# Three more projections per layer in seven products instead of eight, and the next layer's S5 preparation in smaller steps (hybrid decoder trunk, one core)

## The chip, the cores and the metric

One Trainium2 chip, one of its cores. The metric is the device time of one launch in microseconds (us). Everything is fp32. A measurement of this kernel is a median of a few executions.

## The reference, cut to what matters

264 tokens (256 of a prompt, 8 single-token samples) go through two layers of width 1024. In each, one input projection feeds three branches: A (S5, complex diagonal state space), B (SSD, with a gate `z`) and C (retention). Their outputs are gated and summed, projected by `w_out`, and a squared-ReLU MLP follows:

```python
# per layer, xn = rmsnorm(h):
u, z, xbc, dt, q, k, v, g, gates = split(xn @ w_in)
A  = glu(gelu(s5(u)))                          # units u, s5a, s5b
yB = group_rmsnorm(ssd(xbc, dt) * silu(z))     # units x0, x1, z
B  = yB @ w_ssd_out                            # unit ssdo
C  = retention(q, k, v, g) @ w_ret_out         # units qk, v, g, reto
h += (sig(g0) * A + sig(g1) * B + sig(g2) * C) @ w_out    # unit wo
h += square(relu(rmsnorm(h) @ w_up)) @ w_down
```

## The kernel before

Activations lie transposed in SBUF, 1024 channels as 8 blocks of 128 partitions, 264 tokens in the free dimension. A **unit** is one 1024 x 1024 projection. There are 15 per layer, in the order of the list `UNITS`: u, x0, x1, qk, v, g, z, s5a, s5b, gate0, reto, gate2, gate1, ssdo, wo. SyncE loads the weights in chunks of 1 MB into a ring of four slots; a unit is four chunks, a chunk gives two blocks of 128 output channels. For each block TensorE makes 8 matmuls of 128x128 weights on 128x264 tokens (L629, two instructions of the trace per matmul, so 128 per unit) into one of four PSUM banks, and ScalarE (for u and wo VectorE) drains it.

The **MLP** has 32 chunks (16 up, 16 down) in another form, Strassen's with Winograd's sums. A chunk's weights are 2x2 quarters of 4 x 128x128, the tokens are 2x2 quarters too (channel halves by token halves, 132 tokens each); 7 products M1, M2, M6, M5, M7, M4, M3 of 4 matmuls with 132 tokens take the place of 8 (L957, 56 instructions of the trace per chunk). What they need around them: four weight sums per chunk, S1 and S2 on VectorE (`weight_sums`, L1665, L1668), S3 and S4 on GpSimd (L2279, L2283); token sums once per input (`up_token_sums`, L1686 to L1689, on VectorE; for the down half on GpSimd, L2292 to L2295); M1 copied out of PSUM by ScalarE (`keep_first`); and four additions of the rest to it on VectorE (`combine`, L2066 to L2074). M6 waits for S2, M7 for S3, M3 for S4, and M2, M5, M4 for the bank that the combination of the chunk before frees.

Every engine's order is written out by hand; what stands later on an engine waits behind what stands earlier. Around the units other work is put in by functions that run ahead of a given block (`before=`). Those that matter here:

- In unit z TensorE makes the second half of S5's Toeplitz blocks ahead of block 2 (`s5_toeplitz(1)`, L691) and of S5's outputs ahead of block 5 (`s5_outputs(1)`, L707 to L710, four banks Y1). ScalarE takes the latter apart (`keep_outputs(1)`, 20 copies through L998) and then frees these banks, for which the next work of TensorE, L735, waits.
- In unit gate1 TensorE sums squares for SSD's norm ahead of block 5 (`group_means`, L823), ScalarE takes the root ahead of its block 6 (`root_mean`, L1100), VectorE the reciprocal (L2034), GpSimd spreads it over partitions (L2241), VectorE scales the 8 blocks (L2038), and ssdo's first matmuls wait for them one by one.
- In gate0 the fill `sc` copies 16 rows of per-head numbers to all partitions through a table `expand` (L837, 8 matmuls with 128 columns of weights).
- In the MLP of layer 0 layer 1's S5 matrices are prepared: VectorE runs `powers` after chunk 8, `input_factors` after 9, and slices to chunk 24; TensorE `c_and_states` ahead of chunk 10 (L576 transposes, L581 products) and `s5_input_matrices` ahead of 13, 16, 19, 23 (L597); ScalarE copies for them (`keep_c_and_states`). After its chunk n VectorE does S1, S2 of n+2 only when the step of preparation at n is through, and ScalarE's `squared_relu(n)` waits for VectorE's combination of n:

```python
for n in range(UP_CHUNKS):            # ScalarE
    if n > 0:
        squared_relu(n - 1)
    at_chunk(n)                       # n == 10: keep_c_and_states()
    keep_first(n, O_HID + PAIR * n)
```

Of the kernel before, what the change touches and what calls it, by code (L numbers as in the profile page):

```python
# [44 lines left out]
C_COSQ, C_SINQ, C_COSK, C_SINK = 385, 649, 913, 1177  # L45
C_DECAY = 1441
C_CAUSAL = C_DECAY + RET_H * SCORE_W
C_EXPAND = C_CAUSAL + SCORE_W
C_WEND = C_EXPAND + NB * P
# [7 lines left out]
def constant_table():  # L57
# [15 lines left out]
    t[:, C_COSK:C_COSK + TOK] = cos * RET_N ** -0.5  # L73
    t[:, C_SINK:C_SINK + TOK] = sin * RET_N ** -0.5
# [7 lines left out]
    t[:, C_CAUSAL:C_CAUSAL + SCORE_W] = np.concatenate([causal, causal[:, :P]], 1)  # L82
    for m in range(NB):
        for h2 in range(2):
            t[2 * m + h2, C_EXPAND + m * P + h2 * 64:C_EXPAND + m * P + (h2 + 1) * 64] = 1.0
# [41 lines left out]
SB_W = max(O_SM + 2048, O_M + NB * TOK)  # L127
# [11 lines left out]
O_SUMS = O_XC  # L139
O_TUP = O_SUMS + 2 * 3 * 4 * P  # L140
O_SQB = O_TUP
O_TABLES = O_CONST + 388
O_THID = [[O_TABLES + (3 * r + i) * QUARTER for i in range(3)] for r in range(2)] + [
    [O_TABLES + 6 * QUARTER, O_SV + 4096, O_SV + 4096 + QUARTER], [O_XN + i * QUARTER for i in range(3)]]
# [4 lines left out]
def group_of(n):  # L149
    return n if n < UP_CHUNKS else UP_CHUNKS + (n - UP_CHUNKS) // RING  # L150


UNITS = ["u", "x0", "x1", "qk", "v", "g", "z", "s5a", "s5b", "gate0", "reto", "gate2", "gate1", "ssdo", "wo"]
BLOCKS_PER_LAYER = 8 * len(UNITS)
UP_CHUNKS, DN_CHUNKS = 16, 16
MLP_CHUNKS = UP_CHUNKS + DN_CHUNKS
MLP_GROUPS = UP_CHUNKS + DN_CHUNKS // RING
LOADS_PER_LAYER = len(UNITS) + MLP_CHUNKS // RING
DVE_UNITS = ["u", "wo"]
ACT_UNITS = [n for n in UNITS if n not in DVE_UNITS]  # L160


def block_at(lyr, name):
    return BLOCKS_PER_LAYER * lyr + 8 * UNITS.index(name)


def drained_at(lyr, name):
    own = DVE_UNITS if name in DVE_UNITS else ACT_UNITS
    return 8 * (len(own) * lyr + own.index(name))
# [28 lines left out]
for _l in range(DEPTH):  # L198
    for _n in mixer_fills(_l):
# [13 lines left out]
                 s12_ready=2 * MLP_CHUNKS, s34_ready=2 * MLP_CHUNKS, products=3 * MLP_GROUPS, m1_kept=MLP_GROUPS,  # L213
# [16 lines left out]
def build_trunk(nc, t):  # L230

    ctx = ExitStack()
    with ctx:
# [82 lines left out]
        def unit_drained(eng, lyr, name, n):  # L316

            eng.wait_ge(dve_drained if name in DVE_UNITS else act_drained, drained_at(lyr, name) + n)

# [118 lines left out]
        with nc.Block() as block:  # L438
# [69 lines left out]
            def _(pe):  # L508
# [93 lines left out]
                def mixer(lyr, with_prep):  # L602
# [1733 lines left out]
```

## Time and profile before

| | us |
|---|---|
| median of 3 runs | 1512.67 (1512.3 to 1512.79) |
| profiled execution | 1516.13, its span 1514.3 |
| busy in the span: TensorE, VectorE, ScalarE, GpSimd | 1483.1, 924.7, 457.8, 423.6 |

The profile is one execution of its own. Its time is 3.46 us above the median, and 1.83 us of it lie outside the span (before the first and after the last instruction). Busy shares are means over stages that differ, so the views by stretch and the instructions in order of time decide what each place is worth. TensorE's granted clock is 1.00 at full speed, 0.990 over the span.

### The profile page before, as it was taken

The page shows a single profiled execution, that of the slowest core. Times are in us where ns is not written, and L with a number is a line of the kernel's source. Part 1 is how long each engine was busy: PE and PEld are TensorE (multiplying, and loading weights), DVE is VectorE, ACT ScalarE, POOL GpSimd, SP SyncE. Part 2 cuts the span into 40 slices and gives each one's busy share as a digit, 9 for nine tenths or more (in the row PEclk, how much of TensorE's full clock was granted, in tenths as well). Part 3 has the DMA queues.
Part 4 walks back from the last instruction along what each step waited for, and adds up shares of the span by engine and source line. Part 5 has one row for each costly group of instructions (what it writes and reads, how often), then busy time and mean ns, then how long its engine had stood idle before and what let it go on. Part 6 is the DMA issues. An engine that isn't in the chain of part 4 may idle for free.

```text
span 1514.3 us, 23934 instructions
## 1 busy us (share of the span) xinstructions
PE 1483.1 (98%) x9302; PEld 1320.1 (87%) x9302; DVE 924.7 (61%) x2519; ACT 457.8 (30%) x1176; POOL 423.6 (28%) x456
## 2 busy tenths in 40 slices
PE   9999999999999999899999999999999999999997
PEld 7888888888778899799998888888887888999997
DVE  3968984595675246688536549618847742564434
ACT  2114444642343122210011352444524421222001
POOL 0002820021220026365420047000213200376642
PEclk9999999999999999899999999999999999999999
DMA  9533423496476459344464434234954844555541
GB/s 269 159 112 112 142 84 112 114 288 209 131 217 208 143 170 209 112 140 165 150 214 142 131 118 142 89 106 136 321 166 133 257 158 158 157 168 167 167 168 57
DMA packets 294453, 242.28 MB, mean 160 GB/s; under 512 B 31966, under 2 KB 292942, under 8 KB 293982
## 3 DMA queue, kind: packets, MB, share of 16 engines
q1 hardware_dynamic: 209392, 200.46, 42.0%
q10 hardware_dynamic: 84948, 40.29, 9.9%
q8 instruction: 74, 1.21, 0.3%
q14 instruction: 39, 0.32, 0.1%
HBM read 219.87 MB, written 21.12 MB: 159 GB/s over the span
## 4 chain that ended last, share of the span: by engine, by line
PE 80%; DVE 14%; ACT 2%; ACTq 1%; issue 1%; DMA 1%; POOL 0%; DVEq 0%
PE psum L629 46%; PE psum L957 24%; PE psum L653 2%; ACT arena L998 2%; PE psum L708 1%; PE psum L710 1%; DVE arena L1767 1%; PE psum L597 1%; PE psum L707 1%; DVE arena L1849 1%; PE psum L873 1%; DVE arena L1718 1%; DVE arena L1650 1%; DVE arena L1639 1%; PE psum L691 1%
## 5 line engine op out<-in xcount | busy, mean ns | idle before, releaser
L629 PE MATMUL psum<-arena 128*128 128x264 f32 x3840 | 872.9, 387 | 2.0 <-ACT arena L998 2.0
L629 PEld LDWEIGHTS psum<-arena 128*128 128x128 f32 x3840 | 725.9, 190 | 134.8 <-ACT arena L998 3.3
L957 PE MATMUL psum<-arena 128*128 128x132 f32 x3584 | 409.1, 276 | 0.2 <-ACT arena L998 0.2
L957 PEld LDWEIGHTS psum<-arena 128*128 128x128 f32 x3584 | 408.0, 190 | 0.5 <-issue 0.3
L998 ACT ACTIVATE arena<-psum 128x264 f32<-128x264 f32 (+13 forms) x532 | 202.2, 403 | 542.3 <-PE psum L629 260.6
L2279 POOL TENSOR_TENSOR arena<-arena 128x512 f32<-128x512 f32 x64 | 110.8, 1731 | 276.1 <-DVE arena L1665 276.1
L998 ACT ACTIVATE arena<-arena 128x128 f32<-128x128 f32 (+2 forms) x297 | 107.4, 436 | 112.1 <-DVE arena L2046 45.7
L2234 POOL PARTITION_BROADCAST arena<-arena x32 | 43.1, 1348 | 306.0 <-DMA arena<-sample_rows 204.5
L1849 DVE SCALAR_TENSOR_TENSOR arena<-arena 128x128 f32<-128x128 f32 x256 | 84.6, 402 | 21.5 <-ACT arena L998 19.7
L1665 DVE TENSOR_TENSOR arena<-arena 128x512 f32<-128x512 f32 x64 | 53.4, 835 | 51.8 <-PE psum L957 51.4
L2283 POOL TENSOR_TENSOR arena<-arena 128x512 f32<-128x512 f32 x64 | 83.6, 1306 | 0.0
L2210 POOL TENSOR_TENSOR arena<-arena 128x128 f32<-128x128 f32 x64 | 34.1, 533 | 175.7 <-DVE arena L1757 170.8
L1001 ACT ACTIVATE arena<-psum 128x264 f32<-128x264 f32 x96 | 37.2, 392 | 111.0 <-PE psum L629 101.8
L1442 ACT ACTIVATE arena<-arena 128x528 f32<-128x528 f32 x32 | 20.7, 646 | 158.1 <-DVE arena L2074 158.1
L1853 DVE CUSTOM_DVE_ANT_0 arena<-arena 128x128 f32<-128x128 f32 x256 | 57.0, 290 | 1.1
L1668 DVE TENSOR_TENSOR arena<-arena 128x512 f32<-128x512 f32 x64 | 54.2, 846 | 2.2
L2264 POOL TENSOR_TENSOR arena<-arena 128x384 f32<-128x384 f32 x32 | 31.6, 1009 | 79.9 <-ACT arena L1365 79.9
L1767 DVE SCALAR_TENSOR_TENSOR arena<-arena 128x288 f32<-128x288 f32 x96 | 50.9, 530 | 3.4
L1863 DVE SCALAR_TENSOR_TENSOR arena<-arena 128x264 f32<-128x264 f32 x16 | 7.9, 491 | 66.4 <-ACTq L1194 66.3
L2066 DVE TENSOR_TENSOR arena<-arena,psum 128x264 f32<-128x264 f32 x40 | 17.1, 429 | 49.9 <-PE psum L957 40.8
L2241 POOL PARTITION_BROADCAST arena<-arena x16 | 12.1, 756 | 104.1 <-DVE arena L2034 85.0
L2070 DVE TENSOR_TENSOR arena<-arena,psum 128x264 f32<-128x264 f32 x40 | 17.2, 431 | 37.6 <-PE psum L957 37.2
(268 smaller groups left out, 1360.3 us busy)
## 6 DMA issues: line engine op xcount, KB each, us to landing
arena<-in_w_in SPq DMA_DIRECT2D x80, 1024.0 KB, 5.2
arena<-in_w_mlp_up SPq DMA_DIRECT2D x32, 1024.0 KB, 5.4
arena<-in_w_mlp_down SPq DMA_DIRECT2D x32, 1024.0 KB, 5.1
arena<-in_w_s_out SPq DMA_DIRECT2D x16, 1024.0 KB, 5.6
arena<-in_state_ret ACTq DMA_DIRECT2D x16, 512.0 KB, 7.3
out_new_ret_s<-arena ACTq DMA_DIRECT2D x16, 512.0 KB, 7.6
arena<-in_state_ssd ACTq DMA_DIRECT2D x16, 512.0 KB, 5.2
arena<-in_w_ret_out SPq DMA_DIRECT2D x8, 1024.0 KB, 5.2
```

The source lines that it names most:

```text
L629: mm = pe.matmul(banks[b % 4][:, 0:TOK], ring[:, c, k, (b % 2) * P:(b % 2) * P + P], rhs[:, k, :], start=(k == 0), stop=(k == 7))
L957: mm = pe.matmul(product(i), left[:, k, :], right[:, k, :], start=opens and k == 0 and (up or i in OPENS_BANK), stop=closes and k == 3 and ...
L998: return nc.scalar.activation(out, in_, ACT.Copy, scale=scale)
L1001: return nc.scalar.activation(out, in_, ACT.Tanh, scale=scale)
L1665: V.tensor_tensor(place[:, 0, :, :], quad(n % RING, 1, 0), quad(n % RING, 1, 1), ALU.add)\
L1668: V.tensor_tensor(place[:, 1, :, :], place[:, 0, :, :], quad(n % RING, 0, 0), ALU.subtract)\
L1767: ins = V.scalar_tensor_tensor(y, xc[:, k, tap:tap + CONV_OUT], prm[:, wt:wt + 1], y, ALU.mult, ALU.add)
L1849: chain.step(V.scalar_tensor_tensor(st, st, factor(blk, b), outer[:, b % 2, blk, :], ALU.mult, ALU.add))
L1853: ins = V.tensor_tensor_reduce(outer[:, b % 2, blk, :], dec[place][:, blk, :], spread_of(n)[:, queries + blk // 2, :], 1.0, 0.0, ALU.mult, ...
L2234: G.partition_broadcast(spread_of(n).rearrange("p k n -> p (k n)"), arena[32 * q:32 * q + 1, o:o + NB * P]).then_inc(s["spread"], 1)
L2279: G.tensor_tensor(quad(n % RING, 1, 0), quad(n % RING, 0, 0), quad(n % RING, 1, 0), ALU.subtract)\
L2283: G.tensor_tensor(place[:, 2, :, :], quad(n % RING, 0, 1), place[:, 1, :, :], ALU.subtract)\
```

## The change

- **z, ssdo and wo** of both layers take the MLP's form (`fast_chunk`, now L589). A generic pass (`count_uses`) works out which bank, slot and semaphore value each chunk waits for. For z GpSimd makes the token sums after block 3 of x1; VectorE makes S1, S2, keeps M1 and combines, GpSimd S3, S4; ScalarE's tanh then runs on pairs of blocks. For ssdo VectorE makes all four weight sums, and the token sums in two halves between the scalings; the first chunk runs by halves of k. VectorE combines, gates a pair (528 wide), adds it to the sum of the branches and makes wo's token sums. For wo VectorE makes S1, S2, GpSimd S3, S4.
- In z the Toeplitz blocks come after the first three products of chunk 0, S5's outputs after three products of chunk 2.
- `group_means("sn")` ahead of block 4 of gate1.
- `powers` in four parts after chunks 7 to 10, `input_factors` after 11, slices on from 12 to 27; `s5_input_matrices` ahead of 15, 19, 23, 27; ScalarE's copies at chunk 10 ahead of `squared_relu(9)`.
- `sc` without the table: 16 matmuls with 64 columns, the weights one column of the identity read 64 times. Tables for cosine and sine of the keys go (ScalarE scales the copies), the causal mask is 128 wide, tables are loaded once.

```diff
+FAST = [{"z", "ssdo", "wo"}, {"z", "ssdo", "wo"}]
...
-                    def in_z(b):
-                        if b == 2:
-                            s5_toeplitz(1)
-                        elif b == 5:
-                            s5_outputs(1)
-                    unit("z", xn, before=in_z)
...
+                            if c == 0 and i == M6:
+                                layer_wait(pe, lyr, "t_xn_ready", 1)
+                            elif c == 0 and i == M5:
+                                s5_toeplitz(1)
+                            elif c == 2 and i == M5:
+                                s5_outputs(1)
...
+                    for c in range(RING):
+                        fast_chunk((lyr, "z", c), xn, tokens(t_x), before=in_z(c))
...
-                        mm = pe.matmul(o[:, 96 + 17 * b:96 + 17 * b + 17], expand[0:HEADS, b, :], dts[:, DT_RHS, 0:17],
-                                       start=True, stop=True)
+                        for h2 in range(2):
+                            hd = 2 * b + h2
+                            mm = pe.matmul(o[64 * h2:64 * h2 + 64, 96 + 17 * b:96 + 17 * b + 17],
+                                           ident[0:HEADS, hd:hd + 1].to_broadcast([HEADS, HEAD_DIM]), dts[:, DT_RHS, 0:17],
+                                           start=True, stop=True)
...
-                    unit("gate1", xn, before=lambda b: group_means("sn") if b == 5 else None)
-                    unit("ssdo", xc[:, :, 0:TOK], ready="ssd_norm")
-                    unit("wo", m_, ready="merged")
+
+                    unit("gate1", xn, before=lambda b: group_means("sn") if b == 4 else None)
+
+                    def first_ssdo(i, k):
+                        if i in (M1, M2):
+                            pe.wait_ge(s["ssd_norm"], 2 * k + i + 1)
+                        elif i == M6 and k % 2 == 0:
+                            layer_wait(pe, lyr, "t_xc_ready", k // 2 + 1)
...
                     for n in range(UP_CHUNKS):
-                        if n > 0:
+                        if n > 0 and n != 10:
                             squared_relu(n - 1)
                         at_chunk(n)
-                        keep_first(n, O_HID + PAIR * n)
+                        if n == 10:
+                            squared_relu(n - 1)
+                        keep_first(GROUP[lyr, "mlp", n], O_HID + PAIR * n)
...
+                    filled(dve, "K1")
+                    for c in range(RING):
+                        q, at = GROUP[lyr, "z", c], O_ZG + PAIR * c
+                        keep_first(q, at)
+                        fold_first(q, at)
+                        if c < 2:
+                            gelu_argument(2 * c)
+                        fold_middle(q, at)
+                        if c < 2:
+                            gelu_argument(2 * c + 1)
+                        fold_last(q, CHUNK[lyr, "z", c], at)
+                        if c < 2:
+                            weight_sums((lyr, "z", c + 2))
...
+                    for c in range(RING):
+                        q, at = GROUP[lyr, "ssdo", c], O_U + PAIR * c
+                        combine(q, CHUNK[lyr, "ssdo", c], at)
+                        if c < 2:
+                            weight_sums((lyr, "ssdo", c + 2))
+                            other_sums((lyr, "ssdo", c + 2))
+                        unit_drained(dve, lyr, "gate1", 2 * c + 2)
+                        dve.wait_ge(combined, 3 * q + 3)
+                        chain.link(V.scalar_tensor_tensor(pair_at(O_U, c), pair_at(O_QK, c), 1.0, pair_at(O_U, c), ALU.add, ALU.mult))
+                        for k in (2 * c, 2 * c + 1):
+                            V.tensor_tensor(m_[:, k, :], m_[:, k, :], u[:, k, :], ALU.add).then_inc(s["merged"], 1)
+                        if c % 2:
+                            layer_wait(dve, lyr, "merged", 2 * c + 2)
+                            token_sums(m_, t_m, c // 2, s["t_m_ready"])
+                        if c >= 2:
+                            weight_sums((lyr, "wo", c - 2))
...
-                        elif n == 8:
-                            powers()
-                        elif n == 9:
+                        elif 7 <= n < 11:
+                            powers(n - 7)
+                        elif n == 11:
                             input_factors()
```

Three places show how instructions move. First TensorE in unit z of layer 0, around the Toeplitz blocks (L691, now L749); `e_ready` is VectorE's output matrices for S5. Before:

```order
L629 MATMUL psum<-arena 128x264 [waits act_drained]
L629 MATMUL psum<-arena 128x264 x7
L691 MATMUL psum<-arena 32x128 [waits bank_drained0,e_ready]
L691 MATMUL psum<-arena 32x128 x31
L629 MATMUL psum<-arena 128x264 [waits act_drained,w_landed1]
L629 MATMUL psum<-arena 128x264 x7
```

and in the change, from the first product of z:

```order
L589 MATMUL psum<-arena 128x132 [waits act_drained,w_landed0]
L589 MATMUL psum<-arena 128x132 x3
L589 MATMUL psum<-arena 128x132 [waits act_drained]
L589 MATMUL psum<-arena 128x132 x3
L589 MATMUL psum<-arena 128x132 [waits t_xn_ready,s2_ready]
L589 MATMUL psum<-arena 128x132 x3
L749 MATMUL psum<-arena 32x128 [waits bank_drained0,e_ready,act_drained]
L749 MATMUL psum<-arena 32x128 x31
L589 MATMUL psum<-arena 128x132 x4
L589 MATMUL psum<-arena 128x132 [waits s3_ready]
```

The Toeplitz blocks came after two blocks of z and now come after three products. Second, VectorE from the end of the sums of squares for SSD's norm to ssdo. Before:

```order
L2027 TENSOR_TENSOR arena<-arena 128x264 [waits dve_step]
L2031 TENSOR_TENSOR arena<-arena 128x264 [waits ssdsq_0]
L2034 RECIPROCAL arena<-arena 128x264 [waits bank_drained0]
L2038 SCALAR_TENSOR_TENSOR arena<-arena 128x264 [waits rms_spread]
L2038 SCALAR_TENSOR_TENSOR arena<-arena 128x264
```

and in the change, from the second pair of the first chunk's weight sums (L1763, L1765) on; L1815 to L1818 are token sums:

```order
L1763 TENSOR_TENSOR arena<-arena 128x4x128 [waits s4_ready]
L1765 TENSOR_TENSOR arena<-arena 128x512 [waits s2_ready]
L2191 RECIPROCAL arena<-arena 128x264 [waits bank_drained0]
L2195 SCALAR_TENSOR_TENSOR arena<-arena 128x264 [waits rms_spread]
L2195 SCALAR_TENSOR_TENSOR arena<-arena 128x264
L2195 SCALAR_TENSOR_TENSOR arena<-arena 128x264 [waits rms_spread]
L2195 SCALAR_TENSOR_TENSOR arena<-arena 128x264
L1815 TENSOR_TENSOR arena<-arena 128x264 [waits ssd_norm_0]
L1816 TENSOR_TENSOR arena<-arena 128x264 [waits dve_step]
L1817 TENSOR_TENSOR arena<-arena 128x264
L1818 TENSOR_TENSOR arena<-arena 128x264 [waits dve_step]
L2195 SCALAR_TENSOR_TENSOR arena<-arena 128x264 [waits rms_spread]
```

Four weight sums now stand ahead of the reciprocal, and four token sums between the fourth and the fifth scaling (and four more after the eighth). Third, ScalarE at chunk 10 of layer 0's MLP. Before, `squared_relu(9)` (L1442, L1443) stands ahead of the copies of `keep_c_and_states` (64x256 and the like):

```order
L998 ACTIVATE arena<-psum 128x132 [waits products]
L1442 ACTIVATE arena<-arena 128x528 [waits combined]
L1443 ACTIVATE arena<-arena 128x528 [waits act_step]
L998 ACTIVATE arena<-psum 64x256 [waits bank_filled2]
L998 ACTIVATE arena<-psum 64x256
L998 ACTIVATE arena<-psum 64x256 [waits bank_filled3]
```

and in the change (L1514, L1515), where the last of these copies are shown:

```order
L1059 ACTIVATE arena<-psum 64x256
L1059 ACTIVATE arena<-psum 128x512 [waits bank_filled2]
L1059 ACTIVATE arena<-psum 128x384 [waits bank_filled3]
L1514 ACTIVATE arena<-arena 128x528 [waits combined]
L1515 ACTIVATE arena<-arena 128x528 [waits act_step]
L1059 ACTIVATE arena<-psum 128x132 [waits products]
```

The copies moved ahead of the wait for VectorE's combination of chunk 9.

## Rows read from the trace of the kernel before

**Rows 1.** The page: busy time by engine, and the chain that ended last, by line

```profile
PE 1483.1 (98%) x9302; PEld 1320.1 (87%) x9302; DVE 924.7 (61%) x2519; ACT 457.8 (30%) x1176; POOL 423.6 (28%) x456
PE psum L629 46%; PE psum L957 24%; PE psum L653 2%; ACT arena L998 2%; PE psum L708 1%; PE psum L710 1%; DVE arena L1767 1%; PE psum L597 1%; PE psum L707 1%; DVE arena L1849 1%; PE psum L873 1%; DVE arena L1718 1%; DVE arena L1650 1%; DVE arena L1639 1%; PE psum L691 1%
```

**Rows 2.** Busy time by stretch: length, PE, PEld, DVE, ACT, POOL, granted clock, DMA

```profile
600.00:640.00 40.00, 32.89 (x262) 32.30 (x261) 26.47 (x93) 11.37 (x25) 17.19 (x12) 0.83 0.45 112
1360.00:1400.00 40.00, 40.00 (x357) 40.00 (x356) 19.71 (x38) 9.04 (x20) 27.75 (x20) 1.00 0.54 179
```

**Rows 3.** The chain: start, us, what; one whole unit, and four MLP chunks

```profile
911.63 28.61 PE psum L629 x128
...
696.38 25.24 PE psum L957 x224
```

**Rows 4.** Order of time, z of layer 0: PE, ACT; bracket: idle before, and releaser

```profile
241.79 1.96 PE L691 MATMUL psum<-arena 128*32 128x128 f32 x64
...
265.77 10.91 PE L629 MATMUL psum<-arena 128*128 128x264 f32 x48
276.86 0.63 PE L735 MATMUL psum<-arena 128*128 128x128 f32 x4 [0.18 <-ACTq L1194]
...
266.07 10.61 ACT L998 ACTIVATE arena<-psum 32x32 f32<-32x32 f32 x20 [10.69 <-PE psum L710]
```

**Rows 5.** Order of time from gate1 to the end of wo, layer 0: PE, DVE

```profile
481.51 68.08 PE L629 MATMUL psum<-arena 128*128 128x264 f32 x304
549.43 3.73 PE L807 MATMUL psum<-arena 128*128 128x128 f32 x32
...
487.61 1.80 DVE L2034 RECIPROCAL arena<-arena 128x264 f32<-128x264 f32 x1 [12.24 <-ACT arena L1100]
490.21 3.81 DVE L2038 SCALAR_TENSOR_TENSOR arena<-arena 128x264 f32<-128x264 f32 x8 [0.79 <-POOL arena L2241]
```

**Rows 6.** Order of time on DVE, layer 0: a weight sum, token sums, a combination

```profile
542.83 0.68 DVE L1665 TENSOR_TENSOR arena<-arena 128x512 f32<-128x512 f32 x1
...
550.65 0.44 DVE L1686 TENSOR_TENSOR arena<-arena 128x264 f32<-128x264 f32 x1 [0.58 <-ACT arena L998]
...
551.93 0.43 DVE L1689 TENSOR_TENSOR arena<-arena 128x264 f32<-128x264 f32 x1
...
597.40 0.43 DVE L2066 TENSOR_TENSOR arena<-arena,psum 128x264 f32<-128x264 f32 x1 [1.27 <-ACT arena L998]
```

**Rows 7.** Order of time, layer 0's MLP at chunk 10 and later: PE, ACT, DVE

```profile
626.70 1.08 PE L581 MATMUL psum<-arena 128*128 128x128 f32 x4 [7.11 <-ACT arena L998]
...
629.54 22.12 PE L957 MATMUL psum<-arena 128*128 128x132 f32 x168
...
694.41 1.97 PE L597 MATMUL psum<-arena 128*128 128x128 f32 x16 [0.74 <-DVE arena L1639]
...
624.58 0.65 ACT L1442 ACTIVATE arena<-arena 128x528 f32<-128x528 f32 x1 [10.99 <-DVE arena L2074]
...
611.99 0.19 DVE L1581 TENSOR_TENSOR arena<-arena 128x32 f32<-128x32 f32 x1
...
621.52 0.69 DVE L1665 TENSOR_TENSOR arena<-arena 128x512 f32<-128x512 f32 x1
```

**Rows 8.** Order of time, fill `sc` (L837), and products with 64 weight columns (L875)

```profile
383.04 1.93 PE L837 MATMUL psum<-arena 16*128 16x17 f32 x16
...
428.07 0.40 PE L875 MATMUL psum<-arena 128*64 128x128 f32 x4
```

**Rows 9.** Order of time, DVE and POOL side by side in layer 0's MLP

```profile
680.02 0.28 DVE L1631 TENSOR_TENSOR arena<-arena 128x128 f32<-128x128 f32 x1
680.22 1.41 DVE L1632 TENSOR_TENSOR arena<-arena 128x128 f32<-128x128 f32 x1
...
686.73 1.79 POOL L2279 TENSOR_TENSOR arena<-arena 128x512 f32<-128x512 f32 x1 [0.96 <-DVE arena L1665]
688.47 1.33 POOL L2283 TENSOR_TENSOR arena<-arena 128x512 f32<-128x512 f32 x1
...
597.22 1.27 POOL L2283 TENSOR_TENSOR arena<-arena 128x512 f32<-128x512 f32 x1
```

**Rows 10.** Order of time on PE: the work behind an idle time of 2.14 us

```profile
68.17 3.01 PE L597 MATMUL psum<-arena 128*128 128x128 f32 x16 [2.14 <-DVE arena L1639]
```

More of the change, by code:

```diff
@@ L81, in constant_table @@
             t[:, C_WEND + tb * RET_H + h] = gamma ** (SEQ - 1 - tb * P - row)
[L82 to L85, printed above, removed]
+    t[:, C_CAUSAL:C_CAUSAL + P] = causal[:, :P]
     t[:, C_EPS] = EPS
@@ L138 @@
 OPENS_BANK, CLOSES_BANK = (M1, M2, M5, M4), (M1, M6, M7, M3)
[L139 to L144, printed above, removed]
+O_SQB = O_TX
+O_THID = [[O_XC + (3 * r + i) * QUARTER for i in range(3)] for r in range(2)] + [
+    [O_XC + 6 * QUARTER, O_XC + 7 * QUARTER, O_SV + 4096], [O_XN + i * QUARTER for i in range(3)]]
@@ L544, in prep, with tokens @@
+                def tokens(t):
+                    return [t[:, i, :, :] for i in range(4)]
                 def prep(lyr):
@@ L891, in mixer, with first_wo @@
                     unit("gate2", xn)
-                    unit("gate1", xn, before=lambda b: group_means("sn") if b == 5 else None)
-                    unit("ssdo", xc[:, :, 0:TOK], ready="ssd_norm")
-                    unit("wo", m_, ready="merged")
+                    unit("gate1", xn, before=lambda b: group_means("sn") if b == 4 else None)
[5 more added lines that the diff above has]
+                    for c in range(RING):
+                        fast_chunk((lyr, "ssdo", c), xc[:, 0:NB, 0:TOK], tokens(t_xc), before=first_ssdo if c == 0 else None,
+                                   by_halves=c == 0)
+                    def first_wo(i, k):
+                        if i in (M1, M2):
+                            layer_wait(pe, lyr, "merged", 2 * k + i + 1)
+                        elif i == M6 and k % 2 == 0:
+                            layer_wait(pe, lyr, "t_m_ready", k // 2 + 1)
+                    for c in range(RING):
+                        fast_chunk((lyr, "wo", c), m_, tokens(t_m), before=first_wo if c == 0 else None,
+                                   by_halves=c == 0)
                     drained(pe, "sb1")
@@ L965, in final_transposes @@
+                        fast_chunk((lyr, "mlp", n), rhs, tokens(t_x) if up else t_hid[r] + [token_quad(rhs, 0, 1)],
+                                   by_halves=n == 0, opens=up or r == 0, closes=up or r == RING - 1, alone=up, before=first_use)
                 def final_transposes(ready):
@@ L1617, in powers @@
                         chain.wait()
+                    def powers(part):
+                        if part in (0, None):
+                            first_power()
+                        if part in (1, None):
+                            for e_, a_, b_ in ((2, 1, 1), (3, 2, 1), (4, 2, 2)):
+                                product_power(e_, a_, b_)
+                        if part in (2, None):
+                            eighth_power()
+                        if part in (3, None):
+                            quotients()
                     def input_factors():
@@ new lines, in fold_middle, with fold_last @@
+                def fold_middle(q, at):
+                    low, mid, high, middle = parts(at)
+                    dve.wait_ge(combined, 3 * q + 1)
+                    dve.wait_ge(products, 3 * q + 3)
+                    chain.link(V.tensor_tensor(middle, wide_half(high), product_pair(2), ALU.add))
+                    V.tensor_tensor(high, mid, product(M5), ALU.add).then_inc(combined, 1)
+                def fold_last(q, n, at):
+                    low, mid, high, middle = parts(at)
+                    dve.wait_ge(combined, 3 * q + 2)
+                    dve.wait_ge(chunk_done, n + 1)
+                    V.tensor_tensor(middle, middle, product_pair(3), ALU.add).then_inc(combined, 1)
@@ L2248, in layer @@
                     pool.wait_ge(s["newst_ready"], 1)
+                    for c in range(RING):
+                        weight_sums((lyr, "z", c))
                     pool.wait_ge(s["rows_in"], PER_LAYER["rows_in"] * lyr + 32)
```

520 lines of the change are left out of this document (289 added, 231 removed).

## The prediction

> **What bounds the kernel now.** I read the page first. TensorE is busy 98% of the span, and its two lines of dense products are 46% and 24% of the chain that ended last [rows 1]. Then the busy time by stretch, to see whether that 98% is one limit everywhere. From 1360 to 1400 us TensorE works 40.00 of 40 us at granted clock 1.00, VectorE 19.7 and GpSimd 27.8; from 600 to 640 us TensorE works 32.89, and the granted clock is 0.83 [rows 2]. So two things can be had: fewer TensorE instructions in the full stretches, and one hole in the MLP of layer 0. Last I read the order of instructions at z, at the end of the mixer and at that hole, since there the change moves work [rows 4, 5, 7].
>
> **z, ssdo, wo: what is removed.** A unit of 128 instructions with 264 tokens took 28.61 us, four MLP chunks with 224 instructions of 132 tokens took 25.24 us [rows 3]. So a block is 3.58, a chunk 6.31, an instruction of the short form 0.113, and a unit in the new form saves 3.37 if nothing waits: 20.2 us for six units. What comes off, unit by unit:
>
> *z.* TensorE's next work after z, L735, waits until ScalarE has freed the banks Y1. Before, ScalarE's 20 copies took 10.61 us from the end of the Y fills, TensorE had 10.91 of blocks beside them, and the wait was 0.18; from the end of the fills (265.77) to L735 (276.86) it is 11.09 [rows 4]. In the change ScalarE's copies are the same, but TensorE has only 4 products and a chunk left, 4/7 x 6.31 + 6.31 = 9.92, so it waits some 1.17. The gain is therefore what lies ahead of the fills: five blocks (17.88) become two chunks and three products (15.32), with the same Toeplitz blocks between; 2.56 per layer, **5.1 in all**. ScalarE's tanh on pairs and VectorE's S1, S2, M1 copy and combination lie beside TensorE: per chunk two sums at 0.68, a copy and three or four additions at 0.43 [rows 6] make 3.5 of 6.31, and where the first four GELU arguments come in (two per chunk, three operations of 264 columns each, 0.44 by the nearest row [rows 6]) about 6.1, just under. GpSimd's S3, S4 cost 1.79 and 1.33 [rows 9]. Its token sums of xn come in x1, long ahead of z. I cost them at nothing; without that cover four operations of GpSimd's 1.33 [rows 9] would cost 5.3.
>
> *ssdo.* VectorE is asked for more here than anywhere. The four weight sums of chunk 0 (4 x 0.68 = 2.7) lie ahead of the reciprocal, in 12.24 us of idle time [rows 5]: nothing. But M6 of the first chunk waits for token sums that did not exist. Gate1 ends near 492.2 (481.51 and three blocks), M1 and M2 of the first half of k are 8 instructions, 0.9, so M6 is due at 493.1. VectorE begins to scale at 490.21, four scalings take half of 3.81, four token sums 1.71 (550.65 to 552.36) [rows 5, 6]: 493.8, a wait of 0.7. The second half is there after another 1.9 + 1.71, at 497.4; TensorE asks for it 3.15 + 0.7 + 0.9 after 492.2, near 497.0: 0.4 to 0.5. Together 1.2. Then VectorE's load per chunk: four weight sums 2.7, combination 1.7 (four at 0.43 at most), gate of a pair 0.7 (nearest row: 512 wide, 0.68) and two additions 0.86: 6.0 in chunk 0, with token sums for wo 7.7 in chunk 1, then 4.6 and 6.4. Against 6.31 it falls behind in chunk 1 by 1.4, of which chunk 3's M2 (which waits for the bank that chunk 2's first addition frees) sees some 0.9. ssdo and wo together save 6.74 per layer less 2.1; **9.3 in all**. At the end of wo the MLP's first chunk needs an addition (0.43), the pair (0.7), two copies (0.53 each by rows 4) and token sums (1.71), 3.9 in all, but the state products L807 (3.73 [rows 5]) and half a chunk (3.15) lie between: nothing.
>
> **The hole in the MLP.** TensorE waited 7.11 us at L581 for ScalarE's copies [rows 7]. ScalarE was not busy: it had stood 10.99 us in `squared_relu(9)` waiting for VectorE's combination of chunk 9, which stood behind `powers` (611.99 to 621.5) and the weight sums after it [rows 7]. Behind the hole 168 instructions took 22.12 us, where 168 x 0.113 = 18.94, at a lowered clock [rows 2, 7]; 3.18 more. The change removes both links: the copies no longer stand behind the squares, and `powers` comes in four parts of about 2 to 3.5 us, beside which VectorE's 3.1 per chunk fits into 6.31. What stays is TensorE's own round through ScalarE, about one copy, 0.53 (10.61 for 20) [rows 4]. The wait of 0.74 at L597 [rows 7] goes too, since slices end two chunks ahead of use. 7.11 + 3.18 + 0.74 - 0.53 = **10.5**.
>
> **`sc`.** 16 instructions took 1.93 [rows 8], 0.12 each; now 32 with 64 columns of weights. At best half each, no change; at worst the same each, 1.93 more per layer. The nearest row with 64 columns shows 0.10 each with 128 tokens [rows 8], so 1.27 more; with 17 tokens it can hardly be dearer, and I take 1.0, **-2.0 in all**. The Trainium skill (TensorE: Matmul & The Clock Gate, section LDWEIGHTS (loading the stationary operand)) says that a weight load's time goes by its columns, P/1.2 ns; for 64 that is 53 ns, an estimate by which these 32 would cost no more than before and the sum would be 2.0 better. No row here separates this from the number of tokens.
>
> The tables that go, the scale in ScalarE's copies, the mask in two pieces and `group_means` one block earlier lie beside TensorE (`root_mean` stays ahead of block 6): nothing.
>
> **Sum.** 5.1 + 9.3 + 10.5 - 2.0 = 22.9. The profiled execution took 1516.13 and would take 1493.2; the median lies 3.46 under it, so I forecast **1489.8**.
>
> **Rivals.**
> *(1) The hole stays.* If VectorE's four parts still push chunk 9's combination behind, or TensorE's wait at L581 hangs on something else than ScalarE's order, the 10.5 go: 1500.3. For it: the 7.11 are put down to ScalarE, and beside GpSimd one of VectorE's operations can take 1.41 [rows 9], which would stretch a part of `powers`. Against it: ScalarE's copies now wait for TensorE alone.
> *(2) Slower: VectorE and GpSimd in each other's way.* Beside GpSimd's additions VectorE's 128-wide operation with two SBUF inputs took 1.41 instead of 0.28 [rows 9]. In z and wo, 16 chunks, GpSimd's S3 and S4 (3.1 a chunk) run beside VectorE's chain of 3.5 to 6.2. If each chunk's chain waits both out, it is 6.6 to 9.3 against 6.31, and TensorE, which waits for M2's bank, loses up to 3 per chunk: 48, and with waits over 2 us also clock (behind 2.14 of idle time 16 instructions took 3.01 [rows 10] where 1.97 is usual [rows 7]). The change gives nothing from 22.9/16 = 1.4 per chunk on; with 3 it comes to 1489.8 + 48 = 1537.8. Against it: the MLP's chunks with the same four sums ran 25.24 for four without a gap [rows 3], and a combination, which reads PSUM, took 0.43 with GpSimd's 1.27 at work beside it [rows 6, 9]; only S1, S2 and the arguments can be held. The Trainium skill (SBUF — State Buffer, section Who interferes with whom) speaks for this rival: a VectorE instruction with two SBUF inputs contends with a GpSimd one that reads SBUF, and one fully blocks. Rows 9 agree (1.41 for 0.28), and for operands in PSUM the rule names no contention, as the 0.43 shows.
> *(3) No new waits.* If VectorE holds pace in ssdo, `sc` is free and z gives its whole 3.37, another 4.2 + 2.0 + 1.6 are gained: 1482.0.
> *(4) No change.* The hole stays, and waits of (2)'s kind, 0.8 per chunk over 16, eat the 12.4 that are left: within 3 us of before.
>
> **How the numbers follow.** Forecast 0.60; (1) 0.20, (3) 0.12, (2) 0.05, (4) 0.03. The likeliest is 1489.8. The range takes in (3) below, 1482, and (1) above with `sc` at its dear end, 1502. A measurement tells 0.2%, 3 us, from no change: faster 0.92, same 0.03, slower 0.05.
>
> **What would show it.** Right: a z unit's dense products of about 25 us, L735 waiting some 1.2 for ScalarE, one wait of 0.5 to 1 at the first M6 of ssdo, TensorE full at clock 1.00 from 600 to 640 us, no wait over 1 us at the products behind c_and_states. Wrong: a wait for VectorE's combination in every chunk of z or wo (rival 2); a wait of several us left between chunks 9 and 11 (rival 1); the granted clock falling in ssdo, for then waits of about 1 us cost more than their own length.

## The result, and the profile after

The median went from 1512.67 to **1502.87 us** (3 runs, 1502.06 to 1503.1); the ratio is 0.9929 with a 95% interval of 0.9915 to 0.9942. Measured again beside two experiments it was 1502.46, ratio 0.9923 [0.9908, 0.9939]. So the change is faster by about 10 us, where 22.9 was forecast, and the time lies just past the upper end of the range, 1502.0.

The page of the changed kernel, busy time and the chain by line; L687 are the units in blocks, L589 all chunks of seven products:

```profile
PE 1461.2 (97%) x9910; PEld 1323.3 (88%) x9910; DVE 1040.6 (69%) x2711; ACT 451.1 (30%) x1152; POOL 484.9 (32%) x494
PE psum L687 35%; PE psum L589 31%; PE psum L711 2%; ACT arena L1059 2%; PE psum L766 1%; DVE arena L1741 1%; PE psum L768 1%; DVE arena L1903 1%; DVE arena L1730 1%; PE psum L765 1%; DVE arena L1729 1%; PE psum L655 1%; DVE arena L1987 1%; DVE arena L1722 1%; PE psum L941 1%
```

Against [rows 1] TensorE is busy 21.9 us less, but the span fell by 13.0 only (1514.3 to 1501.3): 8.9 us came back as idle time (busy time also holds what a lowered clock adds). The view of the waits on TensorE says for whom (line that waits, releaser: us in all, times, longest):

```profile
PE psum L589 <- DVE arena L1757: 6.0, 4, 2.5
PE psum L589 <- DVE arena L1785: 3.8, 1, 3.8
PE psum L687 <- ACT arena L1059: 3.8, 2, 2.2
...
PE psum L793 <- ACTq L1261: 2.1, 2, 1.1
PE psum L589 <- DVE arena L1818: 1.8, 2, 0.9
```

The first two are in layer 0's MLP, in order of time on TensorE (a row here also ends where the stretch asked for ends, so that its count of instructions says nothing of the next wait):

```profile
609.49 0.60 PE L639 MATMUL psum<-arena 128*128 128x128 f32 x4
...
641.41 3.89 PE L589 MATMUL psum<-arena 128*128 128x132 f32 x16 [3.78 <-DVE arena L1785]
...
674.60 0.61 PE L589 MATMUL psum<-arena 128*128 128x132 f32 x3 [2.54 <-DVE arena L1757]
...
696.93 8.23 PE L589 MATMUL psum<-arena 128*128 128x132 f32 x67 [1.37 <-DVE arena L1757]
...
726.47 8.80 PE L589 MATMUL psum<-arena 128*128 128x132 f32 x72 [1.84 <-DVE arena L1757]
...
754.40 10.77 PE L589 MATMUL psum<-arena 128*128 128x132 f32 x93 [0.24 <-DVE arena L1757]
```

The hole of 7.11 us at the products of `c_and_states` [rows 7] is gone: L639 (before L581) waits for nothing. In its place stand five waits for VectorE, 9.77 us in all. Busy time by stretch shows them as well as the clock:

```profile
600.00:640.00 40.00, 37.62 (x339) 37.19 (x337) 34.17 (x91) 11.21 (x25) 23.49 (x17) 1.00 0.48 150
640.00:680.00 40.00, 36.05 (x296) 35.85 (x297) 33.60 (x65) 4.32 (x8) 21.83 (x15) 0.92 0.34 116
```

From 600 to 640 TensorE works 37.62 instead of 32.89 [rows 2], and from 640 on the granted clock is 0.92: behind the wait of 3.78, 16 instructions took 3.89 us, where 16 x 0.113 = 1.80.

By stages, each from a step of TensorE to the next in the two profiles:

| stage | before | after | gained | forecast |
|---|---|---|---|---|
| start to the first Toeplitz blocks (no dense unit changed) | 192.65 | 189.91 | 2.74 | 0 |
| layer 0, from there to L735 / L793 behind z | 84.21 | 81.77 | 2.44 | 2.56 |
| on to the wait's end in s5a | 36.85 | 37.65 | -0.80 | 0 |
| `sc` and what follows, to gate1's sums of squares | 98.29 | 97.54 | 0.75 | -1.0 |
| on to the MLP's first chunk (ssdo, wo) | 72.07 | 67.18 | 4.89 | 4.64 |
| MLP | 226.98 | 228.67 | -1.69 | 10.5 |
| layer 1, to L735 / L793 | 244.40 | 241.59 | 2.81 | 2.56 |
| on to the wait's end in s5a | 37.07 | 38.33 | -1.26 | 0 |
| s5a to `sc` | 68.93 | 70.61 | -1.68 | 0 |
| `sc` to gate1's sums | 98.29 | 97.52 | 0.77 | -1.0 |
| on to the MLP | 72.07 | 67.18 | 4.89 | 4.64 |
| MLP | 205.12 | 205.35 | -0.23 | 0 |

For gate1's sums one block (3.58) is added to the time after, and taken from the stage behind it, since they moved ahead by one. The forecast had nothing for the 2.74 of the first row, and they are not shown to be the change's: some 1 us comes from the work behind a wait of 2.13 (before 2.14 [rows 10]), where 16 instructions now took 1.97 us, not 3.01; the other 1.8 lie ahead of that wait, whose end falls anywhere from 65.36 to 68.07 us in the profiles of the changed kernel and its variants (68.17 before). Of layer 1's 2.81, 0.35 lie ahead of its first Toeplitz blocks and 2.46 behind them. Without the first row 10.3 of the 13.0 are left, which is the size of the median's 9.8.

### The profile page after: what moved, and what is told of

The parts are those of the page before. It is cut to its first block, busy times and chain, and to the rows that moved or that the text cites. A ratio compares the mean times of both kernels' runs of the same rounds, so it can differ in the third digit from the quotient of the medians.

```text
span 1501.3 us, 25480 instructions
## 1 busy us (share of the span) xinstructions
PE 1461.2 (97%) x9910; PEld 1323.3 (88%) x9910; DVE 1040.6 (69%) x2711; ACT 451.1 (30%) x1152; POOL 484.9 (32%) x494
## 4 chain that ended last, share of the span: by engine, by line
PE 76%; DVE 17%; ACT 2%; ACTq 2%; issue 1%; POOL 0%; DMA 0%; DVEq 0%; POOLq 0%
PE psum L687 35%; PE psum L589 31%; PE psum L711 2%; ACT arena L1059 2%; PE psum L766 1%; DVE arena L1741 1%; PE psum L768 1%; DVE arena L1903 1%; DVE arena L1730 1%; PE psum L765 1%; DVE arena L1729 1%; PE psum L655 1%; DVE arena L1987 1%; DVE arena L1722 1%; PE psum L941 1%
## 5 line engine op out<-in xcount | busy, mean ns | idle before, releaser
L687 PE MATMUL psum<-arena 128*128 128x264 f32 x3072 | 700.4, 387 | 3.8 <-ACT arena L1059 3.8
L687 PEld LDWEIGHTS psum<-arena 128*128 128x128 f32 x3072 | 580.7, 190 | 110.2 <-ACT arena L1059 5.0
L589 PE MATMUL psum<-arena 128*128 128x132 f32 x4928 | 565.7, 276 | 12.1 <-DVE arena L1757 6.0
L589 PEld LDWEIGHTS psum<-arena 128*128 128x128 f32 x4928 | 561.7, 190 | 15.4 <-DVE arena L1757 7.4
L1059 ACT ACTIVATE arena<-psum 128x264 f32<-128x264 f32 (+15 forms) x516 | 194.4, 399 | 567.2 <-PE psum L589 242.6
L2355 POOL TENSOR_TENSOR arena<-arena 128x512 f32<-128x512 f32 x80 | 139.5, 1743 | 357.9 <-DVE arena L1755 357.9
L2357 POOL TENSOR_TENSOR arena<-arena 128x512 f32<-128x512 f32 x80 | 106.9, 1337 | 0.0
L1755 DVE TENSOR_TENSOR arena<-arena 128x512 f32<-128x512 f32 x88 | 71.5, 812 | 43.4 <-PE psum L589 41.1
L1793 DVE TENSOR_TENSOR arena<-arena,psum 128x264 f32<-128x264 f32 x64 | 27.5, 430 | 65.8 <-PE psum L589 65.0
L1757 DVE TENSOR_TENSOR arena<-arena 128x512 f32<-128x512 f32 x88 | 70.9, 806 | 3.0
L1062 ACT ACTIVATE arena<-psum 128x264 f32<-128x264 f32 x80 | 30.8, 391 | 113.5 <-PE psum L687 103.1
L1514 ACT ACTIVATE arena<-arena 128x528 f32<-128x528 f32 x32 | 20.7, 646 | 144.6 <-DVE arena L1801 144.6
L1801 DVE TENSOR_TENSOR arena<-arena,psum 128x264 f32<-128x264 f32 x64 | 27.6, 431 | 47.2 <-PE psum L589 46.4
L1903 DVE SCALAR_TENSOR_TENSOR arena<-arena 128x288 f32<-128x288 f32 x96 | 55.5, 579 | 3.4
L1785 DVE TENSOR_TENSOR arena<-arena,psum 128x264 f32<-128x264 f32 x64 | 27.3, 427 | 43.7 <-PE psum L589 38.5
```

Of the source, the lines that this page charges most:

```text
L589: mm = pe.matmul(product(i), left[:, k, :], right[:, k, :], start=opens and k == 0 and (single or i in OPENS_BANK), stop=closes and k == 3 ...
L687: mm = pe.matmul(banks[b % 4][:, 0:TOK], ring[:, c, k, (b % 2) * P:(b % 2) * P + P], rhs[:, k, :], start=(k == 0), stop=(k == 7))
L1059: return nc.scalar.activation(out, in_, ACT.Copy, scale=scale)
L1755: V.tensor_tensor(place[:, 0, :, :], quad(c, 1, 0), quad(c, 1, 1), ALU.add).then_inc(s1_ready, 1)
L1757: V.tensor_tensor(place[:, 1, :, :], place[:, 0, :, :], quad(c, 0, 0), ALU.subtract).then_inc(s2_ready, 1)
L1903: ins = V.scalar_tensor_tensor(y, xc[:, k, tap:tap + CONV_OUT], prm[:, wt:wt + 1], y, ALU.mult, ALU.add)
```

## Where VectorE loses the time

In order of time on VectorE and GpSimd, the slice operations of the S5 preparation after chunk 12, which stand ahead of the first addition of chunk 13:

```profile
631.33 1.02 DVE L1722 TENSOR_TENSOR arena<-arena 128x128 f32<-128x128 f32 x1
632.27 1.40 DVE L1723 TENSOR_TENSOR arena<-arena 128x128 f32<-128x128 f32 x1
...
636.55 1.53 DVE L1730 TENSOR_TENSOR arena<-arena 128x256 f32<-128x256 f32 x1
...
640.93 0.42 DVE L1785 TENSOR_TENSOR arena<-arena,psum 128x264 f32<-128x264 f32 x1
...
632.16 1.37 POOL L2459 TENSOR_TENSOR arena<-arena 128x528 f32<-128x528 f32 x1
...
636.43 1.37 POOL L2462 TENSOR_TENSOR arena<-arena 128x528 f32<-128x528 f32 x1
```

From 632.2 to 637.8 GpSimd makes the hidden token sums that follow its weight sums of chunk 13. Beside them four of five slice operations take 1.4 to 1.5 us instead of 0.28 to 0.43; the six behind 637.8 take 0.28 to 0.43 each. TensorE waits 3.78 us for L1785 (the first addition). The Trainium skill (SBUF — State Buffer, section Who interferes with whom) says that a VectorE instruction with two SBUF inputs contends with a GpSimd one that reads SBUF; 1.40 for 0.28 agrees, and the additions with a PSUM input keep 0.42. The longest of the four waits for L1757 (the weight sum S2), 2.54 at 674.60, has the same cause by the trace, though no run moved these sums: from 662.8 to 671.7 GpSimd makes weight sums and the next hidden token sums, and the slice operations beside them, from 663.39 on, take 1.37 to 1.52, six of seven. The other three have another place:

```profile
691.47 2.48 DVE L1741 TENSOR_TENSOR arena<-psum,arena 128x512 f32<-128x512 f32 x4
693.87 0.28 DVE L1722 TENSOR_TENSOR arena<-arena 128x128 f32<-128x128 f32 x1
...
696.19 0.69 DVE L1757 TENSOR_TENSOR arena<-arena 128x512 f32<-128x512 f32 x1
```

Chunk 19 ends a group of down chunks. VectorE has the group's combination and sums of squares to do, and the change puts the copy back (`keep_slice`, 2.48) and a slice on the same chunk, ahead of the next weight sums. S2 ends at 696.88, TensorE goes on at 696.93. Chunks 23 and 27 do the same (1.84 and 0.24).

## The experiments

All are edits of the changed kernel. Times are medians of several runs; the kernel before ran beside them (1512.93, 1514.75 and 1513.87 in the three groups e1 to e5, e6 to e9, and the rest). The changed kernel ran again only in the last group (as a1), so for e1 to e9 the differences to it go by its first median, 1502.87; by the ratios to the kernel before (0.9929 for the changed kernel) they come out the same within 2 us.

**e1: the S5 preparation as before.**

```diff
-                        elif 7 <= n < 11:
-                            powers(n - 7)
+                        elif n == 8:
+                            powers(None)
...
-                            elif n in (15, 19, 23, 27):
-                                s5_input_matrices((15, 19, 23, 27).index(n))
+                            elif n in (13, 16, 19, 23):
+                                s5_input_matrices((13, 16, 19, 23).index(n))
```

> The changed kernel with the S5 preparation of layer 0's MLP put back as it was (powers in one piece after chunk 8, slices after 10 to 24, input matrices ahead of 13, 16, 19, 23, ScalarE's copies behind squared_relu(9)); z, ssdo, wo stay as changed. Theory A (the small steps only moved the loss: waits of 9.8 us and some 3 us at a lowered clock in place of 7.1, 1.2 and 3.2): the time is the changed kernel's within 3 us, 1500 to 1504, with the 7 us hole at the products of c_and_states back. Theory B (the small steps are worth what the prediction said, and the loss lies in z, ssdo and wo): 10 us slower, about 1513.

Measured: 1499.59 us, ratio 0.9909 [0.9891, 0.9928]. In its order of time on TensorE the hole is back:

```profile
620.43 1.09 PE L639 MATMUL psum<-arena 128*128 128x128 f32 x4 [6.62 <-ACT arena L1059]
```

and still it is 3 us faster than the changed kernel (the intervals just overlap). The small steps as a whole gain nothing; theory B falls, and the rest of the change alone gives some 13 us.

**e2: the slices elsewhere.**

```diff
-                        elif n in (15, 19, 23, 27):
+                        elif n in (17, 21, 25, 29):
...
-                        elif n in (16, 20, 24):
+                        elif n in (18, 22, 26):
...
-                        elif n in (17, 21, 25):
+                        elif n in (20, 24, 28):
```

> The changed kernel with only the slices put elsewhere: none after chunks 12 and 16 (beside which GpSimd makes the hidden token sums), none on the chunks that end a group of down chunks; slices after 13, 14, then 17, 18, 20 and so on to 28, input matrices ahead of 17, 21, 25, 29. Theory A (the waits come from where the slices stand): the waits of 3.8, 2.5, 1.4 and 1.8 us for VectorE in the MLP go, 10 to 13 us faster than the changed kernel, about 1491. Theory B (VectorE has too much to do in the MLP wherever the slices stand): the waits move, within 4 us of the changed kernel.

Measured: 1503.72 us, ratio 0.9934 [0.9915, 0.9953]: no gain, as theory B has it. The four waits for S2 went, and the one of 3.78 became 1.42, but three new ones came, as this row of TensorE's order of time:

```profile
723.19 1.97 PE L655 MATMUL psum<-arena 128*128 128x128 f32 x16 [3.42 <-DVE arena L1730]
```

I had put the last slice on the chunk that follows a group's end, and there VectorE is still at that group's combination: its trace has the sum of the pair at 714.02 and the slice from 719.27 to 723.14, while TensorE wants it at 719.8. (Two of that slice's operations also took 1.36 and 1.38.) So the room depends on the chunk's place in its group; e6 uses that.

**e3: GpSimd's hidden token sums two chunks later.**

```diff
-                        if n in (5, 9, 13, 17):
-                            hidden_token_sums((n - 5) // 4)
+                        if n in (5, 9, 15, 17):
+                            hidden_token_sums((n - 5 + (n == 15) * -2) // 4)
```

> The changed kernel with one thing moved on GpSimd: the hidden token sums that follow its sums of chunk 13 follow those of chunk 15, where VectorE has no slice beside them. VectorE's order is untouched. Theory A (the wait of 3.8 us for the first addition of chunk 13 comes from VectorE's slice operations standing still beside GpSimd, 1.4 us each instead of 0.28): the wait falls under 1 us and the time by 4 to 7 us. Theory B (the slices are too long for that chunk by themselves): the wait stays over 3 us, the time the same.

Measured: 1497.38 us, ratio 0.9892 [0.9877, 0.9906], 5 us faster. The same slice operations on VectorE, in order of time:

```profile
632.22 1.03 DVE L1722 TENSOR_TENSOR arena<-arena 128x128 f32<-128x128 f32 x1
633.17 0.28 DVE L1723 TENSOR_TENSOR arena<-arena 128x128 f32<-128x128 f32 x1
...
635.83 0.42 DVE L1730 TENSOR_TENSOR arena<-arena 128x256 f32<-128x256 f32 x1
```

Twelve of them end after 4.0 us instead of 8.4, and the wait for L1785 is gone. This is theory A: nothing was changed on VectorE. The wait for L1757 beside the next hidden sums, which were not moved, stays (2.99).

**e5: ScalarE's copies behind `squared_relu(9)` again.**

```diff
-                        if n > 0 and n != 10:
+                        if n > 0:
                             squared_relu(n - 1)
                         at_chunk(n)
-                        if n == 10:
-                            squared_relu(n - 1)
```

> The changed kernel with ScalarE's copies for c_and_states put back behind squared_relu(9), all else as changed (powers in four parts). Theory A (both the order on ScalarE and the length of powers made the hole): TensorE waits 3 to 4 us at the products of c_and_states, the time is 3 to 7 us longer. Theory B (powers in one piece was all of it): no wait over 1 us there, the same time.

Measured: 1510.96 us, ratio 0.9985 [0.9974, 0.9996], 8 us slower, a little more than theory A's 3 to 7. The hole stands at half its length:

```profile
613.68 1.09 PE L639 MATMUL psum<-arena 128*128 128x128 f32 x4 [3.50 <-ACT arena L1059]
```

So the order on ScalarE is needed: with the old order `powers` in parts leaves 3.50 of the 6.62 in e1, and the new order takes the rest. Whether the new order would do it alone, with `powers` in one piece, was not tried. Its one profile is its fastest execution (1508.12, span 1506.3), so part of the 8 us is not seen there.

**e6: the slices placed by the chunk's place in its group.**

```diff
+                        elif n == 13:
+                            slice_part(0, 0)
+                            slice_part(0, 1)
+                        elif n in (14, 15):
+                            slice_part(0, n - 12)
+                        elif n in (17, 21, 25, 29):
...
+                        elif n in (18, 22, 26):
+                            for r in range(1, LIFT):
+                                slice_part((n - 14) // 4, r)
```

> The changed kernel with only the slices of the S5 preparation placed by what e2 showed: the first four after chunks 13, 13, 14, 15; from then on the copy back and one slice after 17, 21, 25 (29: the copy alone) and three slices after 18, 22, 26, none on a chunk that ends a group or follows one (there VectorE still has the group's combination to do); input matrices ahead of 17, 21, 25, 29. Theory A (place decides, and VectorE has room enough): no wait over 1 us for VectorE in layer 0's MLP, 9 to 13 us faster than the changed kernel, 1490 to 1494. Theory B (VectorE is too full in this MLP): waits of 5 us and more in sum, 1498 or more.

Measured: 1489.83 us, ratio 0.9836 [0.9818, 0.9854], 13 us faster than the changed kernel: theory A, but for one wait for VectorE over 1 us that is left in this MLP:

```profile
648.73 11.45 PE L589 MATMUL psum<-arena 128*128 128x132 f32 x99 [1.42 <-DVE arena L1785]
```

**e7: z as before, and the slices as in the change.**

```diff
-FAST = [{"z", "ssdo", "wo"}, {"z", "ssdo", "wo"}]
+FAST = [{"ssdo", "wo"}, {"ssdo", "wo"}]
...
+                    unit("z", xn, before=in_z)
```

> The changed kernel with z in both layers as before (eight blocks of eight matmuls, no token sums of xn, no weight sums for z). Theory A (z gives its forecast 2.6 us per layer): 4 to 6 us slower than the changed kernel, about 1508. Theory B (what z gives is taken back at the wait of s5a for ScalarE, because that chain starts from the same point and has its own length): 0 to 2 us slower, with waits of 0.7 to 1.0 us at s5a in place of 1.6 to 2.2.

Measured: 1507.19 us, ratio 0.9945 [0.9924, 0.9966]. By the medians that is 4 to 5 us slower, by the ratios 2.4 us with overlapping intervals, so the times alone decide nothing. The waits are those of theory B. Order of time on TensorE, layer 0:

```profile
275.80 0.63 PE L793 MATMUL psum<-arena 128*128 128x128 f32 x4 [0.18 <-ACTq L1253]
...
312.66 2.72 PE L687 MATMUL psum<-arena 128*128 128x264 f32 x11 [0.75 <-ACT arena L1051]
```

and of the changed kernel, both layers:

```profile
271.68 0.63 PE L793 MATMUL psum<-arena 128*128 128x128 f32 x4 [1.06 <-ACTq L1261]
...
309.33 2.95 PE L687 MATMUL psum<-arena 128*128 128x264 f32 x12 [1.55 <-ACT arena L1059]
...
1051.58 13.79 PE L687 MATMUL psum<-arena 128*128 128x264 f32 x53 [2.22 <-ACT arena L1059]
```

From the first Toeplitz blocks to L793 the changed kernel takes 81.77 us, e7 84.21; from there to the end of the wait in s5a 37.65 against 36.86, so 0.79 of the 2.44 is given back. In layer 1 the 2.22 of idle time are followed by 53 instructions in 13.79 us, where they take 11.85 at full clock (53 x 0.2235).

Theory B's reason does not hold, though: the chain starts at L793 in both kernels, so it moved ahead together with z. In both its six state stores begin 14.74 or 14.75 us after L793. What differs is the time of one issue, here in layer 0 (ACTq is ScalarE's issue of DMAs), the changed kernel first:

```profile
288.74 1.29 ACTq L1338 DMA_DIRECT2D out_new_s_im_p<-arena  x1
...
292.86 0.47 ACTq L1330 DMA_DIRECT2D out_new_s_im_p<-arena  x1
```

That is 0.82 longer, for the 0.79 that s5a begins later behind L793; in layer 1 another issue took 2.06 instead of 0.47, 1.59 longer, for 38.33 against 36.75, 1.58.

**e8: ScalarE issues the state stores later.**

```diff
-                    store_s5_states()
                     act.wait_ge(s["rows_out"], PER_LAYER["rows_out"] * (lyr + 1))
...
                     nc.scalar.activation(dts[:, DT_E, :], dts[:, DT_E, :], ACT.Exp, scale=-1.0).then_inc(s["dt_exp"], 1)
+                    store_s5_states()
```

> The changed kernel with ScalarE's issue of the stores of the new S5 states (six DMAs, 3.5 to 4.8 us of issue) moved behind its exponential of the time steps, for which VectorE's chain to the sample tokens waits. Theory A (s5a's wait for ScalarE, 1.55 and 2.22 us, is the length of that chain, in which the issues stand): the waits at s5a fall under 0.5 us, 2 to 5 us faster than the changed kernel. Theory B (something else sets that wait, the spreading on GpSimd or the states' loads): they stay within 0.5 us of 1.6 and 2.2, the same time.

Measured: 1497.95 us, ratio 0.9894 [0.9875, 0.9912], some 5 us faster: theory A. Changed kernel, ScalarE in layer 1:

```profile
1028.86 2.06 ACTq L1338 DMA_DIRECT2D out_new_s_re_p<-arena  x1
...
1033.77 0.20 ACT L1372 ACTIVATE arena<-arena 16x1 f32<-16x1 f32 x1 [5.23 <-issue]
```

and in e8, ScalarE and TensorE in layer 0:

```profile
288.23 0.20 ACT L1371 ACTIVATE arena<-arena 16x1 f32<-16x1 f32 x1 [0.79 <-issue]
...
290.21 35.04 PE L687 MATMUL psum<-arena 128*128 128x264 f32 x156
```

The exponentials of the time steps stood behind 4.49 and 5.23 us of issues in the two layers and now stand behind 0.79 and 0.75; s5a runs on without a wait, in both layers. (In the changed kernel the six issues alone took 3.61 and 4.37 us, not up to 4.8.)

**e9, and once more as e11: both edits.**

> Both edits of e6 and e8 on the changed kernel. Theory A (the two losses are separate): the gains add, 1488 to 1491. Theory B (both wait on VectorE's length somewhere else): no better than the better of the two alone.

> e9 once more, on the same chip as the changed kernel and e10: 17 to 19 us faster than the changed kernel if the two losses (12 us in layer 0's MLP, 4 to 6 us at s5a with the lowered clock behind it) are all that separates them, 1484 to 1486.

Measured: e9 1484.77 us, ratio 0.9801 [0.9785, 0.9817]; e11 1484.59, ratio 0.9819 [0.9799, 0.9840], beside 1502.46 for the changed kernel. The gains add up (13 and 5), 18 us under the change and 29 under the kernel before; this is the version to keep. Two of e11's five executions took 1489.39 and 1490.07, which is not explained. In e11 the MLP runs on behind `c_and_states`, in order of time on TensorE,

```profile
608.63 32.78 PE L589 MATMUL psum<-arena 128*128 128x132 f32 x288
```

and its busy time by stretch:

```profile
600.00:640.00 40.00, 39.99 (x361) 39.75 (x360) 33.98 (x89) 12.28 (x28) 24.11 (x17) 1.00 0.50 159
```

**a1: the changed kernel again.**

> The changed kernel itself, once more, beside the next two on one chip: the number from which e10 and e11 are counted. The trace repeats its waits: 1.0 us for ScalarE at L793 and 1.5 to 2.3 at s5a in both layers, 0.9 at the first M6 of ssdo in both, 3.8 and 2.5, 1.4, 1.8 in layer 0's MLP. 1502 to 1504.

Measured: 1502.46, with the same waits, but at s5a 2.5 in both layers, where 1.5 to 2.3 was expected; the long issues took 2.02 and 2.08.

**e10: e9 with z as before.**

> e9 (slices placed, state stores later) with z in both layers as before. With ScalarE's chain off the path at s5a, what z saves ahead of it is no longer taken back. Theory A (the wait at s5a was what ate z's gain): 5 us slower than e9, about 1490, which is z's forecast 2.6 per layer. Theory B (z gives little by itself): within 2 us of e9.

Measured: 1489.61 us, ratio 0.9836 [0.9819, 0.9852]. By the medians that is 5.0 slower than e11, by the ratios 2.6 with overlapping intervals, so the times alone decide nothing; the profiles do. From the first Toeplitz blocks to the fill `sc` in layer 0, e10 and then e11, in order of time on TensorE:

```profile
190.72 1.96 PE L749 MATMUL psum<-arena 128*32 128x128 f32 x64 [1.54 <-DVE arena L1930]
...
380.17 1.11 PE L896 MATMUL psum<-arena 16*64 16x17 f32 x32
...
189.21 1.95 PE L749 MATMUL psum<-arena 128*32 128x128 f32 x64 [1.43 <-DVE arena L1937]
...
376.22 1.11 PE L904 MATMUL psum<-arena 16*64 16x17 f32 x32
```

That is 189.45 us against 187.01, and the same two numbers in layer 1: 2.44 per layer, theory A. With the stores out of the chain, z in seven products is worth 4.9, close to the 5.1 of the prediction; with them in it, the same stretches gave 1.64 in layer 0 and lost 0.79 in layer 1 (changed kernel against e7).

## Why the prediction was wrong

*z.* Right ahead of L735: 2.44 and 2.46 for 2.56, and the wait for ScalarE 1.06 and 1.04 for 1.17. Missing was the next wait behind it, at s5a: it hangs on a chain over ScalarE, VectorE and GpSimd, and the sum left that chain at its old length. The chain starts at L735 and so came earlier with z, but it had grown: one issue of a state store took 1.29 and 2.06 where it took 0.47. 0.80 and 1.26 us were taken back there, and 1.7 more by the clock in layer 1.

*ssdo and wo.* 9.8 for 9.3. The first M6 waited 0.92 (forecast 0.7). The 0.4 to 0.5 at the second half and the 0.9 at M2 of chunk 3 do not appear; instead 440 instructions took 50.36 us, 0.114 each where the MLP's take 0.113, about 0.8 per layer without a wait in the trace.

*`sc`.* Wrong in sign, small in size: +1.5 for -2.0. The 32 products took 1.11 us, as this row shows, against 1.93 for 16 [rows 8]:

```profile
378.74 1.11 PE L904 MATMUL psum<-arena 16*64 16x17 f32 x32
```

With 64 columns and 17 tokens one takes 0.035, under a third of 0.12. The nearest row (128 tokens, 0.10) was a poor neighbour: it has 128 rows of weights and 128 tokens against 16 and 17, and which of the two makes it dearer is not shown. The Trainium skill's rule for the weight load (TensorE: Matmul & The Clock Gate, section LDWEIGHTS (loading the stationary operand)) had the right side: the estimate from it was 53 ns, and the trace is cheaper still, 35.

*The hole.* This is the step that failed: "7.11 + 3.18 + 0.74 - 0.53 = 10.5". Each of its losses went as forecast (L639 does not wait, nor does L655 in the MLP), and the MLP is 1.69 us longer. I priced what the change takes out of the MLP and the four parts of `powers`; the slices that it moves along with them I put at nothing, having looked only at when TensorE needs them ("slices end two chunks ahead of use"), not at where each stands against GpSimd's hidden sums and against the ends of the down groups. That cost 9.77 us of waits and some 3 us of clock, 12.2 of the 12.6 us by which the profiles fall short of 22.9. e3 shows the first cause by itself (5 us back by moving one set of GpSimd's sums alone), e6 takes away both (13 us back by placing the slices); the ends of the groups were not tried alone, but in e2 the slices put right behind them brought three new waits: with the slices placed the kernel takes 1489.83, the forecast being 1489.8 (that they agree so closely is chance: `sc` is 3.5 better there, and the waits of 1.42 in the MLP and of 1.6 at s5a in both layers are not in the sum).

*The rivals.* (1) has the result's size, 1500.3, but not its reason: the hole did not stay, another took its place. (2) named the mechanism, operations of VectorE standing still beside GpSimd, and looked for it in z and wo, where no wait came of it; it struck in the MLP.

Left open: why one store's issue on ScalarE is longer. In every profile with z in seven products one of the six state stores of layer 0 (with the stores in the change's place the last, moved the third; there also one of layer 1) took 1.3 to 2.2 us, and in all three with z in blocks (before, e7, e10) the stores on these lines took 0.47 each. What ties it to z was not tried; single stores of the SSD states took 0.9 to 1.4 instead of 0.39 in some profiles of either kind, before among them.

## What to carry to other kernels

When a change moves a helper engine's work to cure one wait, list every place the moved work lands, with what that engine and the one it shares a port with do there, and price those places like new code; the cured wait is the easy half. In a loop whose steps differ (here, which of four down chunks ends a group) the room for extra work differs from step to step by the work of one step. And follow a gain to the next wait behind it, and measure there the chain that the wait hangs on: here it moved ahead with the gain, but one issue in it had become longer, and moving six issues off it gave the gain back.

## What was not expected of the hardware

An idle time of 2.09 to 2.16 us at the same place [rows 10] was followed by 16 instructions in 1.97 us in seven of the thirteen profiles of this case and in 2.56 to 3.59 in the other six, which came some 1 us later to the fill after the next. At s5a idle times of 2.05, 2.07 and 2.31 us cost no clock, and 2.22, 2.29, 2.44 and 2.50 cost 1.7 us each. So the loss of clock behind an idle time of about that length is not certain, and a forecast that takes it from one profile carries 1 to 2 us of chance. And 64 columns of weights on 17 tokens cost 0.035 us, under a third of the form with 128 columns.
